# Casts ahead of the gate maps and copies of the recurrent state, moved to GpSimd

### Which function is being tuned?

```python
xn = rmsnorm(x)                                  # x: (16, 2048, 1024) prompt, (16, 32, 1024) sample
xa, ga, u, v, gates = split(xn @ w_in)           # 1024 -> 6144
xc = causal_conv(xa, width 4)                    # branch A
r = sigmoid(blockdiag(xc, w_a) + b_a);  i = sigmoid(blockdiag(xc, w_x) + b_x)
log_a = -8 * r * softplus(-lam)
h = linear_scan(exp(log_a), sqrt(1 - exp(2*log_a)) * i * xc, h0)
o_a = (h * gelu(ga)) @ w_br_a
o_b = (gelu(u) * spatial_gate(layernorm(gelu(v)))) @ w_br_b      # branch B
x = x + rmsnorm((sigmoid(g_a) * o_a + sigmoid(g_b) * o_b) @ w_out)
x = x + rmsnorm((silu(gate) * up) @ w_ffn_out)   # gate, up = split(rmsnorm(x) @ w_ffn_in), 1024 -> 5632
```

### What does the change do?

In the unit of two tiles the cast of the convolution's output ahead of the gate maps is made by GpSimd instead of ScalarE; in the later tiles ScalarE keeps it. In all tiles the copy of the scan's last column into the state is made by GpSimd instead of VectorE. The scheduler still lists the stage of the cast under ScalarE.

```diff
@@ xcb_(c)
-                    act(lambda e: e.activation(out=xcb[:, i, 0:nt], in_=xcf[:, f, 0:nt], func=AF.Copy), nt, [("xcf", f)], [("xcb", i)])
+                    (pool if M == 2 else act)(lambda e: e.tensor_copy(out=xcb[:, i, 0:nt], in_=xcf[:, f, 0:nt]) if M == 2 else e.activation(out=xcb[:, i, 0:nt], in_=xcf[:, f, 0:nt], func=AF.Copy), nt, [("xcf", f)], [("xcb", i)])
@@ scan(c)
-                    dve(lambda e: e.tensor_copy(out=hst[:, c:c + 1], in_=chI[:, j, np_ - 1:np_]), 1, [("chI", j)], [("hst", c)])
+                    pool(lambda e: e.tensor_copy(out=hst[:, c:c + 1], in_=chI[:, j, np_ - 1:np_]), 1, [("chI", j)], [("hst", c)])
```

### What did one profiled run look like?

The page is one execution under the profiler, slowest core; times in us unless marked ns, Lnnn a source line. Parts: engine busy times, 40 slices in busy tenths (PEclk is TensorE's granted clock), DMA queues, the critical chain, the costliest instruction groups (busy, mean ns, idle before and its releaser), DMA issues.

```text
span 2083.8 us, 34649 instructions; the slowest of 8 cores (2072.5 to 2083.8 us)
## 1 busy us (share of the span) xinstructions
PE 2051.6 (98%) x10729; PEld 1016.0 (49%) x10729; DVE 1194.1 (57%) x1887; ACT 920.5 (44%) x1556; POOL 359.1 (17%) x728
## 2 busy tenths in 40 slices
PE   8999999999999999999999999999999999999998
PEld 3444444444444444444454455545565555455554
DVE  4788477624784267843666258624872688345243
ACT  5488467214761256512662157313742484133111
POOL 3211243102311122001210032002200221121000
PEclk9999999999999999999999999999999999999999
DMA  9965669998578874776654475547666746685562
GB/s 203 175 138 104 175 180 216 191 214 248 172 183 188 231 240 132 194 195 206 222 186 159 152 258 187 191 144 231 223 215 203 249 149 203 229 258 183 195 204 81
DMA packets 113670, 401.41 MB, mean 193 GB/s; under 512 B 14089, under 2 KB 14097, under 8 KB 113490
## 3 DMA queue, kind: packets, MB, share of 16 engines
q1 hardware_dynamic: 96786, 340.43, 49.4%
q0 software_dynamic: 16272, 57.68, 17.4%
q10 hardware_dynamic: 432, 1.09, 0.2%
HBM read 403.26 MB, written 53.54 MB: 219 GB/s over the span
## 4 chain that ended last, share of the span: by engine, by line
PE 92%; DMA 3%; DVE 2%; issue 1%; ACT 1%; POOL 1%; ACTq 0%; DVEq 0%; POOLq 0%; SPq 0%
PE ps L788 64%; PE ps L1384 14%; PE ps L1282 5%; PE ps L1078 5%; PE ps L969 1%; DMA wring<-wall 1%; DMA xin<-xp 1%; PE ps L684 1%; PE ps L1397 1%; PE ps L1141 1%; DMA x<-xp 1%; ACT ffT L678 0%; DVE chI L1008 0%; DVE xcf L951 0%; ACT ffT L669 0%
## 5 line engine op out<-in xcount | busy, mean ns | idle before, releaser
L788 PE MATMUL ps<-xnT,wring 128*128 128x512 bf16 (+2 forms) x5696 | 1154.1, 359 | 6.1 <-DVE hst L1011 3.3
L788 PEld LDWEIGHTS ps<-xnT,wring 128*128 128x128 bf16 x5696 | 553.5, 98 | 555.0 <-issue 17.2
L1384 PE MATMUL ps<-wring,ffT 128*128 128x512 bf16 x1364 | 295.9, 379 | 0.0
L1363 ACT ACTIVATE sgt<-ps 128x512 f32<-128x512 f32 (+2 forms) x198 | 109.6, 555 | 390.4 <-PE ps L788 370.2
L1367 DVE SCALAR_TENSOR_TENSOR sgt<-sgt,ps 128x512 f32<-128x512 f32 (+2 forms) x198 | 125.2, 632 | 200.1 <-PE ps L788 194.6
L1384 PEld LDWEIGHTS ps<-wring,ffT 128*128 128x128 bf16 x1364 | 133.4, 98 | 160.7
L951 DVE SCALAR_TENSOR_TENSOR xcf<-xa,vecs_sb,xcf 128x512 f32<-128x512 f32 (+2 forms) x240 | 162.9, 679 | 25.6
L1369 DVE SCALAR_TENSOR_TENSOR ffT<-sgt,ps 128x512 bf16<-128x512 f32 (+2 forms) x198 | 125.9, 636 | 38.9 <-PE ps L788 34.7
L500 POOL DMA_DIRECT2D wring<-wall x113 | 64.4, 572 | 423.6 <-PE ps L788 277.9
L656 POOL TENSOR_SCALAR stats<-stats 128x1 f32<-128x1 f32 (+1 forms) x132 | 37.1, 281 | 534.4 <-ACT ffT L669 440.4
L1407 ACT ACTIVATE sgt<-ps 128x512 f32<-128x512 f32 x66 | 38.6, 593 | 193.8 <-PE ps L1384 182.1
(11 more groups left out here) (165 smaller groups left out, 2088.9 us busy)
## 6 DMA issues: line engine op xcount, KB each, us to landing
wring<-wsc SPq DMA_DIRECT2D x473, 512.0 KB, 4.6
wring<-wall POOLq DMA_DIRECT2D x107, 512.0 KB, 10.8
wsc<-wring SPq DMA_DIRECT2D x68, 512.0 KB, 8.8
x<-xp SPq DMA_DIRECT2D x31, 512.0 KB, 7.7
yp<-x SPq DMA_DIRECT2D x29, 512.0 KB, 7.1
xin<-xp SPq DMA_DIRECT2D x28, 512.0 KB, 6.8
wring<-wsc SPq DMA_DIRECT2D x12, 256.0 KB, 2.8
wring<-wall POOLq DMA_DIRECT2D x6, 256.0 KB, 6.6
```

What stands on the lines that cost most here:

```text
L788: mm(lambda e, k=k: e.matmul(ps[:, b, 0:nt], lhsT=wv[:, k, m * 128:(m + 1) * 128], rhs=rhsT[:, k, 0:nt], start=(k == 0), stop=(k == NCH - ...
L1363: act(lambda e: e.activation(out=sgt[:, i, 0:nt], in_=ps[:, b, 0:nt], func=AF.Tanh, scale=0.5), nt, [("ps", b)], [("sgt", i)])
L1384: mm(lambda e, j=j, kk=kk, b=b, PT=PT, col=col: e.matmul(ps[:, b, :], lhsT=ffT[:, j, col:col + 128], rhs=wv[:, kk, :], start=(j == 0), sto ...
```

### How fast was the old version?

| what | us |
|---|---|
| median of three runs | 2086.51 (2083.87 to 2179.25) |
| profiled execution, its own time | 2085.36 |
| its span on the slowest core (7) | 2083.8 |
| TensorE matmul busy | 2051.6 (98%) |
| VectorE busy | 1194.1 (57%) |
| ScalarE busy | 920.5 (44%) |
| GpSimd busy | 359.1 (17%) |

### What did the forecast say?

The prediction took TensorE, busy for 98% of the span, to bound the kernel. Gains of at most about 5 and 3 us, mostly hidden gate-map delays and a reshuffled order were expected to sum near zero: 2085 us, range 2074 to 2101.

### Faster or slower?

The edit hardly moved the run time (-0.3%).

The changed kernel took 2081.48 us (median of 13 runs) beside 2085.38 us for the kernel before; the ratio is 0.997, with a 95% interval of 0.996 to 0.998. All ratios, and all medians in the table further down, are over undisturbed runs, in which both dies show the same clock. The gain is some 4 to 6 us on the slowest core, whichever of these figures it is taken from. The spans of the profiled executions show more: the median of the eight cores went from 2081.7 to 2070.6 us, while the slowest went from 2083.8 (core 7) to 2080.6 us (core 3).

What follows compares the result with a forecast made beforehand.

Steps and rivals of the forecast that it cites:

- no more than a few microseconds: Whole kernel: hardly any moved work sets the end; at most about 5 us from 104 to 260 us and 3 us elsewhere.
- the slow way: First two tiles: casts stuck behind GpSimd's weight-load issues idle TensorE 2.5 us before each of 16 gate maps; 40 us lost, 2127 us.
- the term it set to zero: Later instructions: the order computed from assumed costs shifts, for a few microseconds either way; the sum was expected near zero.
- the bound of the stretch: From 104 to 260 us: TensorE's 2.1 us idle and 3.1 us of filler matmuls limit the gain to about 5 us.
- the route of what could be given back: From 104 to 260 us: ScalarE, freed of 13 casts of 0.625 us (8.1 us), can give back TensorE's gaps.
- the prices on GpSimd: First two tiles: a cast estimated at 1.27 us, 16 some 20 us; gate maps can start about 0.6 us later, mostly hidden.
- the wait for a state copy: TensorE waited once, 3.3 us, for a state copy; at most 3 us could be won there.

### Why was the prediction right or wrong?

**The main cause.** The kernel got 0.3% faster mainly because the scheduler, told that the casts and copies run on GpSimd, came to another order of all instructions. In it TensorE finds useful matmuls where it had waited, or run filler matmuls on an identity, for the last scan products of the first two tiles and, some 100 us later, ahead of the transposes of normalised rows. With the new order run on the old engines the kernel took 0.9980 of the time before (0.9967 to 0.9993), and 7.7 us less on the median of the eight cores, where the change took 10.2 us less; with the old order on the new engines, the filler matmuls after 104 us left out, it took 1.0016, the same as the old order on the old engines without them (1.0015). From 104 to 420 us TensorE was idle or on fillers for 12.2 us before, 3.4 us after, and 5.0 us with the new order on the old engines. Whether the new engines add the small rest is open.

**Right: no more than a few microseconds.** The prediction argued that TensorE is busy for 98% of the span, that the moved work lies off its path, and gave 2085 us with a range of 2074 to 2101 us and "within 2%" at 0.95. The measured 2081.48 us lies in that range. That the moved work sets no end held: in the old order the new engines gained nothing measurable, and after the change no wait of TensorE is put down to a cast on GpSimd, so the slow way that the prediction named (2.5 us lost before each of 16 gate maps) did not come. That the new order stayed within the range is in part luck, since nothing in the prediction bounds it.

**Wrong: the term it set to zero.** It wrote that the computed order "shuffles the order later on, for a few microseconds either way" and let that cancel. This term was most of the gain. It also acts early: by the first matmul of the second FFN product, at some 430 us, the eight cores are 6 to 10 us ahead in the profiled executions. From there to the end the lead changes by between 5.4 us lost and 7.1 us won, core by core.

**Wrong: the bound of the stretch.** It bounded what can be given back by the gaps from 104 to 260 us, 2.1 us idle and 3.1 us of fillers, and so at most 5 us. The kernel has 19 more fillers between 312 and 352 us, 4.1 us at 0.216 us each; they stand in other waits, of which 16 went too. A bound on waits has to cover all the matmuls of the filler line, which run to 351.7 us, and count a filler by its spacing and not by its latency of 0.378 us, which overlaps with the next matmul.

**Wrong: the route of what could be given back.** It held that a freer ScalarE closes those gaps. ScalarE lost 8.1 us of casts in the stretch, and with the old order kept and the fillers left out TensorE waited as long with the casts on GpSimd as on ScalarE: 3.3 us beside 3.2 us and 1.3 us beside 1.3 us on every core, both for the products of the scan with the gelu gate (line 1021) on VectorE. The place of these in the lists is fixed when the program is built.

**Wrong: the prices on GpSimd.** The cast was estimated at 1.27 us, after an addition with the same output; it took 0.648 us as the mean of 16, against 0.625 us on ScalarE, so the 0.6 us by which each gate map was to start later were not there to pay. The Trainium skill, page "GPSIMD Engine Reference", section "4.1 Engine selection", says that GpSimd is about 2 times slower than VectorE for operations with two inputs and roughly at line rate with one; this trace agrees: the addition of two inputs takes 1.27 us on GpSimd, where VectorE takes 0.69 us for a product of two inputs with the same output (line 1021), and the cast of one input takes 0.65 us on GpSimd. The copies were booked as 11 us taken from VectorE without a price: a copy of one column took 0.154 us there and 0.336 us on GpSimd, 24.2 us for all 72. No wait of TensorE is put down to it; GpSimd was busy for 19% of the span.

**Wrong in part: the wait for a state copy.** The 3.3 us that TensorE waited around 80 us were put down to a state copy and counted as something to win. The trace of the kernel before rules the copy out: on core 7 one copy was done at 80.3 us, before TensorE went idle at 81.1 us, and the next ran at 84.1 us, but on core 1 the same matmuls start at 79.9 us, 1.9 us before its second copy. On five of the other cores the profile puts the wait down to a load of weights (0.6 to 4.5 us), and after the change it does so on all eight (1.5 to 5.0 us). So it was most likely a load in both; no run was made on it.

**Given back.** The median core won some 10 us, the slowest 4 to 7. On core 3, which ended last in the profiled execution, the lead was 7.3 us at the first matmul of the second FFN product (434.9 to 427.6 us) and 1.9 us at the end (2082.5 to 2080.6 us). From 430 to 2000 us its TensorE waited 6.4 us for ScalarE at line 1238, and 0.5 us there before. This is no mark of the change: over the eight cores the same wait is 0.2 to 4.5 us before and 0 to 6.4 us after. Which cores lose in this way differs from run to run; why was not tried.

### What carries over to other kernels?

Where a scheduler orders the program from assumed costs, moving an operation to another engine is two changes, the engine and a new order of everything. Price them apart: run the new order on the old engines and the old order on the new ones. When either half of a change gives much of the gain, as here, that points to the order, and the scheduler is then worth looking at before the operation; no run here tried the scheduler itself.

### What did the runs show of the hardware?

Filler matmuls in waits paid for themselves. Leaving 32 of them out did not give back their 6.9 us; the waits stayed, the granted clock went from 1.00 to between 0.89 and 0.95 in the 32 us around the first of them, and the median core took 2.9 us more (2085.9 beside 2083.0 us). The Trainium skill, page "TensorE: Matmul & The Clock Gate", section "Part 1: The HAM clock gate", says that idle time of TensorE returns it to the lower of its two clocks. Here that was seen behind most waits of 3.2 or 3.3 us, not all. With the old order and no late fillers, on the old engines and on the new, the same 16 matmuls follow such a wait on each of 16 cores: on three they took 3.61 us, as at the upper clock level, and on thirteen 4.9 to 6.6 us. Behind the wait of 1.3 us on core 1 the 16 matmuls took 3.61 us.

A cast of 128x512 from float32 to bfloat16 takes about the same time on GpSimd (0.65 us) as on ScalarE (0.625 us). A copy of a single column takes 0.154 us on VectorE; on GpSimd it takes 0.184 us in the median, but 0.336 us in the mean and 0.715 us at the longest.
